# Decoder layer on eight cores: the feed-forward input projections by Strassen's seven products

## The chip, the cores and the metric

One Trainium2 chip runs the program on 8 cores. Every core takes one prompt sequence of 2048 tokens and 16 sample tokens; the cores exchange nothing. A core has TensorE (PE; its weight loads are PEld), VectorE (DVE), ScalarE (ACT), GpSimd (POOL) and SyncE (SP), and 16 DMA engines. The metric is the device time of the slowest core, in microseconds (us).

## The reference

One decoder layer: a half-step SwiGLU feed-forward, a gated mixer (depthwise convolution and pooling), a second half-step feed-forward. The part that is changed is the product of `h` and `w_in`:

```python
def swiglu(h, w_in, w_out):            # h (tokens, 1024), w_in (1024, 2*2816)
    gt, up = jnp.split(h @ w_in, 2, axis=-1)
    return (jax.nn.silu(gt) * up) @ w_out

# first half-step, and in the same way the second
h = x * (1 + sc1) + sh1
x = layer_norm(DN_ALPHA * x + FFN_RES * gt1 * swiglu(h, ffn1_w_in, ffn1_w_out), ln1_g, ln1_b)
```

## The kernel before, in words

Activations lie with channels on the partitions. A core's tokens form two groups: GA has 1044 columns (1024 prompt tokens, 16 sample tokens, 4 of padding), GB has 1024. A group's matmuls go in column tiles of 348 (three, GA) or 512 (two, GB). The order of stages is feed-forward 1 on GA and GB, mixer on GA and GB, feed-forward 2 on GA and GB. Each feed-forward has an input stage (`ffn_in`) and an output stage (`ffn_out`; for the last one `tail`).

`ffn_in` runs over 11 weight blocks and in each over two output chunks j of 128 hidden channels, 22 in all. For one j, PE makes the gate chunk in three PSUM banks and the up chunk in three others, each from 8 channel chunks times the column tiles. ACT takes Silu of the gate bank into `scr`, DVE multiplies it with the up bank into the bf16 `R`. In the first feed-forward of GA the first four j are made before the shift of h is known, and `finish_early` ends them later; the stage there has 18 j. Below, "chunk" means one j.

Weights come by DMAs that convert float32 to bf16. GpSimd issues them (they are queue q0, software_dynamic) into `ring`, four slots of 8 KB a partition, and each waits until PE has left the slot. All other DMAs go through SyncE (q1, hardware_dynamic).

Work of other stages is hung into `ffn_in` by `hook(j)` and by `bg.step`, one step of a generator: `gen_ln`, a layer norm in 10 steps after its statistics; `build_toep`, 32 masks for the convolution, made by DVE in `VS` and written to `tp_dr`; `ada_block`, the conditioning matmuls (1 MB of bf16 weights each); `sample_conv_state`, three DVE instructions on `sconvT`, which is loaded into `VS`.

Every instruction is recorded by `Sched.add` in program order, and each engine runs its own list in that order. A wait is set wherever an instruction reads or writes what another engine or a DMA touched before. So an instruction that waits holds up all that stands behind it on its engine. The line numbers of the profile are those of the helpers: L354 is every matmul of `mm`, L319 every `tt` (two tensors), L322 every `stt`, L315 every `act`, L303 every DMA.

## Time and profile before

| what | value |
|---|---|
| runs | 1558.19 us median of 3 (1556.72 to 1636.6) |
| profiled execution, slowest core | span 1559.8 us (cores 1550.0 to 1559.8); no other time of it is shown |
| PE busy | 1479.5 us, 95% of the span, 9252 instructions |
| PEld busy | 859.2 us, 55% |
| DVE busy | 695.6 us, 45%, 950 instructions |
| ACT busy | 483.4 us, 31%, 699 instructions |
| POOL busy | 133.9 us, 9%, 251 instructions |
| granted PE clock | 0.990 over the core's span |

Busy shares are means over stages with different limits. In the page's row of slices PE shows 9 tenths in almost all of the 40 slices, and the DMA engines show 9 in the first nine. A row of the windows view gives, for one stretch, its length, the busy time and the number of instructions of PE, PEld, DVE, ACT and POOL, then the granted clock (1.00 is the upper level, 2.4 GHz), the share of the 16 DMA engines and what they moved. In the views by line a row gives the count, then busy us and mean ns of one.

### The profile page before, as it was taken

What the parts mean: (1) busy time and instruction counts of PE and PEld (TensorE: products, weight loads), DVE (VectorE), ACT (ScalarE), POOL (GpSimd) and SP (SyncE); (2) the same over time, 40 slices, a digit from 0 to 9 for tenths busy, and PEclk for the clock granted to TensorE, in tenths of its full rate; (3) what the DMA queues carried; (4) which work ended last, traced back from release to release, by engine and by line L of the source; (5) the groups of instructions that cost most, each with busy time, mean ns of one, the idle gap of its engine ahead of it and who ended that gap; (6) DMA issues with size and microseconds to landing.
All of it is one profiled execution on the core that took longest, in us unless ns stands there. A gap on an engine that the chain in (4) does not pass through costs nothing.

```text
span 1559.8 us, 24566 instructions; the slowest of 8 cores (1550.0 to 1559.8 us)
## 1 busy us (share of the span) xinstructions
PE 1479.5 (95%) x9252; PEld 859.2 (55%) x9322; DVE 695.6 (45%) x950; ACT 483.4 (31%) x699; POOL 133.9 (9%) x251
## 2 busy tenths in 40 slices
PE   2899999999999999999998989999999999999995
...
GB/s 195 160 170 177 209 190 194 170 145 204 143 114 176 115 234 190 128 122 91 98 146 195 213 142 107 104 109 150 130 189 158 71 136 96 110 170 138 77 62 96
DMA packets 95013, 227.04 MB, mean 146 GB/s; under 512 B 10880, under 2 KB 36224, under 8 KB 94720
## 3 DMA queue, kind: packets, MB, share of 16 engines
...
q1 hardware_dynamic: 57216, 99.22, 20.6%
...
q8 instruction: 76, 1.25, 0.3%
...
## 4 chain that ended last, share of the span: by engine, by line
PE 84%; DMA 8%; DVE 3%; ACT 2%; issue 2%; SPq 1%; POOL 0%; DVEq 0%; ACTq 0%; POOLq 0%
PE ps L354 79%; DMA VS<-R 4%; PE ps L844 3%; DMA ring<-ffn_w_in 2%; SPq L303 1%; DVE VB L322 1%; PE ps L428 1%; DMA cwv<-tp_dr 1%; DMA XS<-tp_dr 1%; DVE hA L319 1%; ACT L315 1%; DVE R L319 0%; ACT rstd_sb L315 0%; PE ps L619 0%; ACT scr L315 0%
## 5 line engine op out<-in xcount | busy, mean ns | idle before, releaser
L354 PE MATMUL ps<-hB,ring 128*128 128x512 bf16 x2000 | 445.9, 381 | 9.6 <-ACT scr L315 4.0
L354 PE MATMUL ps<-R,ring 128*128 128x348 bf16 (+3 forms) x2558 | 430.5, 327 | 12.0 <-DMA ring<-ffn_w_in 10.7
L354 PE MATMUL ps<-hA,ring 128*128 128x348 bf16 x2880 | 433.7, 310 | 4.8 <-ACT scr L315 3.1
L354 PEld LDWEIGHTS ps<-hA,ring 128*128 128x128 bf16 x2880 | 278.0, 97 | 154.0 <-issue 6.1
L354 PEld LDWEIGHTS ps<-R,ring 128*128 128x128 bf16 x2570 | 248.6, 98 | 186.6 <-issue 12.7
L354 PEld LDWEIGHTS ps<-hB,ring 128*128 128x128 bf16 x2048 | 200.3, 98 | 248.1 <-issue 13.3
L319 DVE TENSOR_TENSOR R<-ps,scr 128x1024 bf16<-128x1024 f32 (+2 forms) x108 | 123.8, 1153 | 401.5 <-PE ps L354 357.3
L315 ACT ACTIVATE scr<-ps 128x1024 f32<-128x1024 f32 (+1 forms) x132 | 135.9, 1030 | 530.7 <-PE ps L354 527.1
L315 ACT ACTIVATE scr<-VB 128x1044 f32<-128x1044 f32 (+3 forms) x56 | 51.5, 919 | 314.9 <-DVE VB L322 120.8
L322 DVE SCALAR_TENSOR_TENSOR VB<-ps,modT,XS 128x1024 f32<-128x1024 f32 (+4 forms) x56 | 55.0, 983 | 95.1 <-PE ps L354 87.6
L319 DVE TENSOR_TENSOR VB<-VB,mean_sb 128x512 f32<-128x512 f32 (+4 forms) x90 | 82.2, 914 | 0.0
L303 POOL DMA_DIRECT2D ring<-ffn_w_in x88 | 46.9, 536 | 404.1 <-PE ps L354 389.8
L322 DVE SCALAR_TENSOR_TENSOR VB<-VB,pT,rstd_sb 128x1044 f32<-128x1044 f32 (+3 forms) x56 | 62.3, 1113 | 9.8 <-ACT rstd_sb L315 4.4
L315 ACT ACTIVATE VB<-VB,pT 128x1044 f32<-128x1044 f32 (+4 forms) x60 | 58.0, 971 | 11.3 <-DVE ts L319 5.0
L354 PE MATMUL ps<-VS,ring 128*128 128x348 bf16 (+1 forms) x318 | 58.6, 337 | 0.1
L319 DVE TENSOR_TENSOR R<-R 128x518 f32<-128x518 f32 (+6 forms) x68 | 51.3, 789 | 14.9 <-ACT R L315 6.2
L303 POOL DMA_DIRECT2D ring<-w_in x40 | 21.1, 528 | 415.1 <-PE ps L354 406.8
L322 DVE SCALAR_TENSOR_TENSOR scr<-scr,ps 128x1044 f32<-128x1044 f32 (+1 forms) x16 | 19.7, 1232 | 73.7 <-PE ps L354 73.7
L319 DVE TENSOR_TENSOR ts<-ps,modT 128x16 f32<-128x16 f32 x24 | 4.2, 173 | 108.4 <-PE ps L354 108.4
L844 PE MATMUL ps<-VS,XS 128*128 128x256 bf16 x432 | 50.4, 273 | 1.5 <-ACT scr L315 1.2
L303 POOL DMA_DIRECT2D ring<-ffn_w_out x53 | 29.0, 548 | 244.1 <-PE ps L354 226.0
L844 PEld LDWEIGHTS ps<-VS,XS 128*128 128x128 bf16 x432 | 42.1, 98 | 8.9 <-issue 2.5
(155 smaller groups left out, 813.9 us busy)
## 6 DMA issues: line engine op xcount, KB each, us to landing
ring<-ffn_w_in POOLq DMA_DIRECT2D x88, 512.0 KB, 10.8
ring<-w_in POOLq DMA_DIRECT2D x40, 512.0 KB, 8.5
...
ring<-w_ada POOLq DMA_DIRECT2D x32, 512.0 KB, 10.0
XS<-tp_dr SPq DMA_DIRECT2D x48, 288.0 KB, 4.7
tp_dr<-VS SPq DMA_DIRECT2D x32, 288.0 KB, 8.9
XS<-x_b SPq DMA_DIRECT2D x16, 512.0 KB, 8.5
VS<-R SPq DMA_DIRECT2D x128, 64.0 KB, 6.7
```

The costliest lines, as they stand in the source:

```text
L303: ins = e.dma_start(out=dst, in_=src, **kw)
L315: S.add("act", lambda e: e.activation(out=out, in_=in_, func=func, bias=bias, scale=scale), reads=[in_] + aps(bias, scale), writes=[out])
L319: S.add(eng, lambda e: e.tensor_tensor(out=out, in0=in0, in1=in1, op=op), reads=[in0, in1], writes=[out])
L322: S.add("dve", lambda e: e.scalar_tensor_tensor(out=out, in0=in0, scalar=scalar, in1=in1, op0=op0, op1=op1), reads=[in0, in1] + aps(scalar ...
L354: ins = e.matmul(o, lt, rt[:, c0:c0 + n], start=(i == 0), stop=(i == nk - 1))
L428: ins = e.matmul(ps[:, bank, m * 17:(m + 1) * 17], v[:, k, m * 128:(m + 1) * 128], cT[:, k, :], start=(k == 0), stop=(k == KC - 1))
L844: ins = e.matmul(ps[:, bk, t * NM:(t + 1) * NM], toep[gi % NTOEP][:, d * 128:(d + 1) * 128], GP[:, gi, GHAL - d:GHAL - d + NM], start=(d = ...
```

## The change

Each chunk's two products of 8 channel chunks are replaced by seven products of 4 channel chunks, each over half of the group's columns (512 in GB, 522 in GA as two tiles of 261). The token halves are the columns of a 2 by 2 block matrix B, the two halves of the 1024 channels its rows; gate and up rows and channel halves make the 2 by 2 matrix A. Sums of B (T1 to T4) are made once a stage, on DVE; T4 overwrites B12 in place. The four weight sums S1 to S4 of every pair (the gate and up chunk of one j, called q) are made into a ring slot, S1 and S3 on GpSimd, S2 and S4 on DVE. PE adds into a PSUM bank that ACT has copied in between, and the steps of pair q stand between those of pair q-1. Three ring slots instead of four hold weights of this stage. `gen_ln` steps are halved in three stages, `bg_steps` takes two of them in each fourth iteration; masks are built one a chunk from j=12 on and three per output chunk in `ffn_out`; conditioning blocks 4 to 8 are loaded into `XS` ahead of use, 13 to 15 move to the output projection of the first mixer.

```diff
-        def ffn_in(g, f, hook, b0=0):
...
+        class Quads:
+            def __init__(self, g, f, tbuf, widx, sidx, extra, b0=0):
...
+                self.B11, self.B12 = hh[:, 0:4, 0:H], hh[:, 0:4, H:2 * H]
+                self.B21, self.B22 = hh[:, 4:8, 0:H], hh[:, 4:8, H:2 * H]
...
+                self.sets = [0, 4, 2] if g.s else [0, 1, 3, 4, 5]
+                self.fset = 6 if g.s else 2
...
+            def tsum(self, *which):
+                T1, T2, T3 = self.T
+                for w in which:
+                    if w == 1:
+                        tt(T1, self.B12, self.B11, ALU.subtract)
+                    elif w == 2:
+                        tt(T2, self.B22, T1, ALU.subtract)
+                    elif w == 3:
+                        tt(T3, self.B22, self.B12, ALU.subtract)
+                    else:
+                        for k in range(4):
+                            tt(self.B12[:, k, :], self.B21[:, k, :], T2[:, k, :], ALU.subtract)
...
+            def ssum(self, q, *which):
...
+                    if w == 1:
+                        tt(s_(1), a(1, 0), a(1, 1), ALU.add, eng="pool")
+                    elif w == 2:
+                        tt(s_(2), s_(1), a(0, 0), ALU.subtract)
+                    elif w == 3:
+                        tt(s_(3), a(0, 0), a(1, 0), ALU.subtract, eng="pool")
+                    else:
+                        tt(s_(4), a(0, 1), s_(2), ALU.subtract)
...
+            def run(self, hook, bgs):
+                T1, T2, T3 = self.T
+                v3, pv3 = self.v3, self.pv3
+                for i in range(self.q0, self.nq + 1):
+                    q, p = i, i - 1
+                    new, old = q < self.nq, p >= self.q0
+                    if old:
+                        P = self.st[p]
+                        self.prod(P["a"], self.stile(p, 3), T3, False, False)
+                        P["u3"] = self.buf()
+                        act(v3(P["u3"]), pv3(P["a"]), AF.Copy)
+                    if new:
+                        N = self.st[q] = {"a": self.pset()}
+                        self.prod(N["a"], self.wtile(q, 0, 0), self.B11, True, False)
+                        N["s1"] = self.buf()
+                        act(v3(N["s1"]), pv3(N["a"]), AF.Copy)
+                    if old:
+                        tt(v3(P["u3"]), pv3(P["d"]), v3(P["u3"]), ALU.add)
+                    if new:
+                        self.ssum(q + 1, 1, 2)
+                        self.prod(self.fset, self.wtile(q, 0, 1), self.B21, True, True)
+                        tt(v3(N["s1"]), pv3(self.fset), v3(N["s1"]), ALU.add)
+                        act(N["s1"], N["s1"], AF.Silu)
...
+                    if old:
+                        self.prod(P["a"], self.wtile(p, 1, 1), self.B12, False, True)
+                        tt(v3(h0), pv3(P["a"]), v3(P["s1"]), ALU.mult)
+                    bg.step(bgs(i))
+                    if new:
+                        self.ssum(q + 1, 3)
+                        self.prod(N["a"], self.stile(q, 2), T2, False, False)
+                        N["u2"] = self.buf()
+                        act(v3(N["u2"]), pv3(N["a"]), AF.Copy)
+                    if old:
+                        self.prod(P["d"], self.stile(p, 4), self.B22, False, True)
+                        tt(v3(P["u2"]), pv3(P["d"]), v3(P["u2"]), ALU.add)
+                        act(P["u2"], P["u2"], AF.Silu)
+                        tt(h1, P["u2"], P["u3"], ALU.mult)
+                    if new:
+                        N["d"] = self.pset()
+                        self.prod(N["d"], self.stile(q, 1), T1, True, False)
+                        self.ssum(q + 1, 4)
+                    if old:
+                        hook(p)
+                        del self.st[p]
+                    if q % 2 == 0 and q > self.q0:
+                        self.load()
...
+            for k in range(10 + 3 * oc, min(13 + 3 * oc, NG)):
+                build_toep(k)
+            if oc % 2 == 0:
                 ada_block(9 + oc // 2)
+            if oc == 6:
+                q = qs[0] = Quads(GB, 0, thirds(xs_flat, 512), (1, 3, 2), 0, cwv_f)
+                q.load()
+                q.tsum(1, 2)
+                q.ssum(0, 1, 2)
...
+        qs[0].load()
+        qs[0].load()
+        qs[0].tsum(3, 4)
+        qs[0].ssum(0, 3, 4)
         scv = sample_loads(sconvT, 480)
...
         def hook_f1in_b(j):
-            bg.step(1)
-            if j < 8:
-                sample_conv_state(scv, j)
+            if j % 2 == 0 and j < 16:
+                sample_conv_state(scv, j // 2)
...
+        def bg_steps(i):
+            return 2 if i % 4 == 3 else 1
```

The first place is DVE in feed-forward 1 on GB. Before, one chunk with its hook and one layer-norm step is this (`R<-ps,scr` is the product of up and gate, `rstd_sb` the statistics, the last three rows the sample state):

```order
L319 TENSOR_TENSOR R<-ps,scr0 128x1024 [waits prog_pe,prog_act]
L319 TENSOR_TENSOR rstd_sb<-ps,rstd_sb 128x348 [waits prog_pe,prog_act]
L319 TENSOR_TENSOR VS<-VS,cws 128x480 [waits d_sx480,d_s_k]
L580 TENSOR_REDUCE ctx<-VS 128x16 [waits prog_dve]
L582 TENSOR_SCALAR ctx<-ctx,pT 128x16 [waits prog_dve]
```

Now one iteration, the fourth of the stage, is this (`ring<-ring` are S2 and S4; `R<-ps` and `R<-scr1` the two halves of the result):

```order
L319 TENSOR_TENSOR scr1<-ps,scr1 128x512 [waits prog_pe,prog_act]
L319 TENSOR_TENSOR ring<-ring 128x512 [waits prog_pool,d_w11,d_w10]
L319 TENSOR_TENSOR cwv<-ps,cwv 128x512 [waits prog_pe,prog_act]
L319 TENSOR_TENSOR R<-ps,scr0 128x512 [waits prog_pe]
L319 TENSOR_TENSOR VB<-VB,mean_sb 128x1044
L322 SCALAR_TENSOR_TENSOR VB<-VB,pT,rstd_sb 128x1044 [waits prog_dve]
L319 TENSOR_TENSOR scr1<-ps,scr1 128x512 [waits prog_pe]
L319 TENSOR_TENSOR R<-scr1 128x512 [waits prog_act]
L319 TENSOR_TENSOR ring<-ring 128x512 [waits d_w11]
L319 TENSOR_TENSOR VS<-VS,cws 128x480
L590 TENSOR_REDUCE ctx<-VS 128x16 [waits prog_dve]
L592 TENSOR_SCALAR ctx<-ctx,pT 128x16 [waits prog_dve]
```

One product per chunk has become five instructions on PSUM and `scr` and two weight sums, with the layer norm and the sample state among them.

The second place is SyncE where feed-forward 1 passes from GA to GB. Before, all masks (`tp_dr<-VS`) stand ahead of the loads of x for GB, and the sample state follows:

```order
L303 DMA tp_dr<-VS 128x1152 [waits prog_dve] x28
L303 DMA XS<-x_b 128x1024 [waits prog_act]
...
L303 DMA XS<-x_b 128x1024 [waits d_xi1,prog_act]
L303 DMA VS<-sconvT 128x8x480 [waits prog_pe,d_tw4,d_tw5,d_tw6,d_tw0,d_tw1,d_tw2,d_tw3]
L303 DMA xr1a<-VB 128x1044 [waits prog_act] x5
```

Now the last 16 masks stand directly ahead of it:

```order
L303 DMA XS<-x_b 128x1024 [waits d_xi0,prog_act]
L303 DMA XS<-x_b 128x1024 [waits d_xi1,prog_act]
L303 DMA tp_dr<-VS 128x1152 [waits prog_dve] x16
L303 DMA VS<-sconvT 128x8x480 [waits d_tw4,d_tw5,d_tw6,d_tw0,d_tw1,d_tw2,d_tw3]
L303 DMA xr1a<-VB 128x1044 [waits prog_act] x8
```

The load of the sample state waits for the last masks, of which the very last is built after the last matmul of the output stage.

The third place is DVE at the same passage, after the last matmul of `ffn_out` on GA. Before, the sums for the layer norm are followed by the first chunk's product. Now this stands there:

```order
L319 TENSOR_TENSOR hA<-hA,VB 128x1044 [waits prog_dve]
L319 TENSOR_TENSOR hA<-hA,scr1 128x1044 [waits prog_dve,prog_act]
L319 TENSOR_TENSOR VS<-mask_sb,cwv 128x1152 [waits d_tw3]
L319 TENSOR_TENSOR XS<-hB 128x2048
L319 TENSOR_TENSOR hB<-hB,XS 128x512 [waits prog_dve]
L319 TENSOR_TENSOR hB<-hB,XS 128x512 x3
L319 TENSOR_TENSOR ring<-ring 128x512 [waits d_w21,d_w01]
L319 TENSOR_TENSOR ring<-ring 128x512 [waits d_w01,prog_pool]
L319 TENSOR_TENSOR scr0<-ps,scr0 128x512 [waits prog_pe,prog_act]
```

A mask, T3, T4 in four pieces, S4 of pair 0 and S2 of pair 1 have come between the sums and the first instruction that frees a PSUM bank of the new stage.

## Rows read from the trace of the kernel before

**Rows 1.** The page, chain that ended last: its share of the span by engine.
```profile
PE 84%; DMA 8%; DVE 3%; ACT 2%; issue 2%; SPq 1%; POOL 0%; DVEq 0%; ACTq 0%; POOLq 0%
```

**Rows 2.** Windows view: input stage 1 GA, its output stage, input stages 1 GB, 2 GA, 2 GB.
```profile
73.00:204.60 131.60, 131.60 (x1025) 87.22 (x1022) 49.56 (x71) 23.76 (x26) 16.93 (x32) 1.00 0.96 184
204.60:287.00 82.40, 82.40 (x662) 54.86 (x662) 27.79 (x47) 16.57 (x15) 11.83 (x23) 1.00 0.98 190
287.00:441.00 154.00, 151.51 (x780) 70.39 (x792) 71.02 (x111) 48.24 (x49) 15.86 (x30) 1.00 0.88 159
1069.50:1229.00 159.50, 158.38 (x1117) 103.57 (x1118) 53.74 (x47) 49.09 (x47) 13.75 (x26) 1.00 0.71 134
1308.50:1469.00 160.50, 158.95 (x728) 72.42 (x742) 54.86 (x49) 39.88 (x42) 13.55 (x23) 1.00 0.63 125
```

**Rows 3.** Chain in order of time: start us, us, matmuls of 512, 256 and 348 columns.
```profile
458.41 0.86 PE ps L619 x4
...
593.93 3.94 PE ps L844 x36
597.88 3.56 PE ps L354 x24
```

**Rows 4.** View by line, shapes apart: DVE and ACT instructions like those added or moved.
```profile
L322 DVE SCALAR_TENSOR_TENSOR VB<-VB,pT,rstd_sb 128x1044 f32<-128x1044 f32 x24 | 31.3, 1305 | 5.0 <-ACT rstd_sb L315 2.6
...
L319 DVE TENSOR_TENSOR VB<-VB,mean_sb 128x1044 f32<-128x1044 f32 x24 | 29.7, 1237 | 0.0
...
L319 DVE TENSOR_TENSOR VB<-VB,mean_sb 128x512 f32<-128x512 f32 x40 | 27.4, 685 | 0.0
...
L315 ACT ACT_TABLE_LOAD x20 | 25.7, 1283 | 16.4 <-DVE rstd_sb L319 4.5 <-DMA cin<-c_all 3.1 <-PE ps L354 2.8
...
L319 DVE TENSOR_TENSOR VS<-mask_sb,cwv 128x1152 bf16<-128x1152 bf16 x32 | 22.7, 750 | 0.0
...
L315 ACT ACTIVATE scr<-VB 128x512 f32<-128x512 f32 x8 | 5.0, 630 | 36.9 <-DVE VB L322 31.6 <-DVE hB L319 5.3
...
L315 ACT ACTIVATE mean_sb<-ps 128x512 f32<-128x512 f32 x5 | 3.0, 592 | 6.9 <-PE ps L718 6.9
```

**Rows 5.** Timeline of DVE, feed-forward 1 passing to GB: start us, us, instruction.
```profile
286.92 1.30 DVE L322 SCALAR_TENSOR_TENSOR VB<-ps,modT,VB 128x1044 f32<-128x1044 f32 x1
...
288.41 1.24 DVE L319 TENSOR_TENSOR hA<-hA,VB 128x1044 f32<-128x1044 f32 x1
289.56 1.24 DVE L319 TENSOR_TENSOR hA<-hA,scr 128x1044 f32<-128x1044 f32 x1
...
295.71 0.65 DVE L319 TENSOR_TENSOR VS<-VS,cws 128x480 f32<-128x480 f32 x1
296.46 0.65 DVE L580 TENSOR_REDUCE ctx<-VS 128x16 f32<-128x480 f32 x1
297.22 0.23 DVE L582 TENSOR_SCALAR ctx<-ctx,pT 128x16 f32<-128x16 f32 x1
```

**Rows 6.** Timeline of DVE in `finish_early`; in brackets idle time, and what ended it.
```profile
90.17 1.28 DVE L322 SCALAR_TENSOR_TENSOR R<-mean_sb,mpv,scr 128x1024 bf16<-128x1024 f32 x1 [1.19 <-ACT scr L315]
```

**Rows 7.** Timeline of SyncE's queue: the load of the sample state is issued.
```profile
261.51 0.38 SPq L303 DMA_DIRECT2D VS<-sconvT  x1
```

**Rows 8.** DMA view, whole run: queue q1; then issues, KB, median us to landing.
```profile
q1 hardware_dynamic: 57216, 99.22, 20.6%
...
ring<-ffn_w_in POOLq DMA_DIRECT2D x88, 512.0 KB, 10.8
...
tp_dr<-VS SPq DMA_DIRECT2D x32, 288.0 KB, 8.9
...
VS<-sconvT SPq DMA_DIRECT2D x1, 1920.0 KB, 29.7
```

**Rows 9.** DMA view, 283 to 296 us: queue, packets, MB, share of 16 engines.
```profile
q0 software_dynamic: 560, 2.04, 98.1%
q1 hardware_dynamic: 96, 0.15, 5.6%
```

More of the change, by code:

```diff
@@ L342, in P3, with mm @@
             return ap.rearrange("p (t n) -> p t n", n=g.NB)
-        def mm(outs, lhs, rhs, nk, order=None, mid=None, i0=0, i1=None):
+        def mm(outs, lhs, rhs, nk, order=None, mid=None, i0=0, i1=None, first=True, last=True):
             order = list(range(nk)) if order is None else list(order)
@@ L353, in fn @@
                     for o, c0, n in outs:
-                        ins = e.matmul(o, lt, rt[:, c0:c0 + n], start=(i == 0), stop=(i == nk - 1))
+                        ins = e.matmul(o, lt, rt[:, c0:c0 + n], start=(first and i == 0), stop=(i == nk - 1), skip_group_check=not first)
                     return ins
@@ L361, in build_program, with ring_order, ring_set @@
         rctr = [0]
+        rslots = [0, 1, 2, 3]
+        def ring_order():
+            k = rctr[0] % len(rslots)
+            return rslots[k:] + rslots[:k]
+        def ring_set(order):
+            rslots[:] = order
+            rctr[0] = 0
         def wblock(src, n=SLOT, key=()):
-            s = rctr[0] % NSLOT
+            s = rslots[rctr[0] % len(rslots)]
             rctr[0] += 1
@@ L759, in gen_ln @@
                         xs[c] = v
-                        act(v, v, AF.Identity, bias=pv(bname, c))
                         dma("sp", "xo%d" % c, [(dst[c], v)], [v], [dk(dname, c)])
-                        h_main(g, c, v, mod, "act")
+                if halves:
+                    yield
+                if k < KC:
+                    v = chunk(VB, g, k)[:, r0:r0 + rn]
+                    stt(v, v, pv(gname, k), rs_, ALU.mult, ALU.mult)
+                if 0 <= c < KC and mod is not None:
+                    h_main(g, c, xs[c], mod, "act")
                 yield
@@ L777, in wpk, with mixer @@
             return ("wp_dr", 0, 1, 8 * h, 8 * h + 8)
-        def mixer(g, x1name, x1src):
+        def mixer(g, x1name, x1src, hook_wo):
             first = g is GA
@@ L1111, in build_program, with hook_f1in_a @@
         shift_bias(vs)
+        qa = Quads(GA, 0, thirds(h_flat["b"], 522), (0, 2, 3), 1, pw_f, 2)
+        qa.load()
+        qa.tsum(1, 2)
         early_keep(3)
-        ffn_in(GA, 0, hook_f1in_a, 2)
+        qa.ssum(qa.q0, 1, 2)
+        qa.tsum(3, 4)
+        qa.ssum(qa.q0, 3, 4)
+        qa.load()
+        qa.load()
+        def hook_f1in_a(j):
+            if 4 <= j < 8:
+                finish_early(j - 4)
+            if j == 4:
+                consts_early()
+            if j % 3 == 2 and j >= 5:
+                if j > 5:
+                    ada_block(4 + (j - 8) // 3, ada_xs)
+                if j < 20:
+                    ada_load(4 + (j - 5) // 3, ada_xs)
+            if j >= 12:
+                build_toep(j - 12)
+            if j == 20:
+                consts_late()
@@ L1145, in build_program @@
+        qs[0].run(hook_f1in_b, bg_steps)
         bg.drain()
@@ L1162, in build_program, with hook_wo_a, hook_wo_b @@
         bg.add(gen_ln(GB, "ln1_g", "ln1_b", 3, xr_d["b", 1], "xr1b"))
-        mixer(GA, "xr1a", xr_d["a", 1])
+        def hook_wo_a(oc):
+            if oc in (1, 3, 5):
+                ada_block(13 + oc // 2)
+        def hook_wo_b(oc):
+            if oc == 6:
+                q = qs[0] = Quads(GA, 1, thirds(VS, 522), (0, 1, 3), 2, pw_f)
+                q.load()
+                q.load()
+                q.tsum(1, 2)
+                q.ssum(0, 1, 2)
+        mixer(GA, "xr1a", xr_d["a", 1], hook_wo_a)
         bg.add(gen_ln(GA, "ln2_g", "ln2_b", 6, xr_d["a", 2], "xr2a"))
-        mixer(GB, "xr1b", xr_d["b", 1])
+        mixer(GB, "xr1b", xr_d["b", 1], hook_wo_b)
+        qs[0].load()
+        qs[0].tsum(3, 4)
+        qs[0].ssum(0, 3, 4)
         dma("sp", "o_s", [(gls_d[:, :], gls[:, :, :].rearrange("p c s -> p (c s)")),
@@ L1170, in build_program @@
             [gls[:, :, :], ups[:, :, :], ncp_sb[:, :, :, :], uhalo[:, :, :, :]], [])
-        bg.add(gen_ln(GB, "ln2_g", "ln2_b", 6, xr_d["b", 2], "xr2b"))
+        bg.add(gen_ln(GB, "ln2_g", "ln2_b", 6, xr_d["b", 2], "xr2b", halves=True))
+        ada_load(16, ada_xs)
         def hook_f2in_a(j):
-            bg.step(1)
             if j in (4, 9):
-                ada_block(16 + j // 9)
+                ada_block(16 + j // 9, ada_xs)
+                if j == 4:
+                    ada_load(17, ada_xs)
             if j == 16:
                 shift_state()
-        ffn_in(GA, 1, hook_f2in_a)
+        qs[0].run(hook_f2in_a, bg_steps)
         bg.drain()
@@ L1183, in build_program, with hook_f2out_a @@
         feed.fill()
-        ffn_out(GA, 1, 8, feeder(feed), lambda oc: None)
-        bg.add(gen_ln(GA, "ln3_g", "ln3_b", None, y_d["a"], "y_a"))
-        ffn_in(GB, 1, lambda j: bg.step(1))
+        def hook_f2out_a(oc):
+            if oc == 6:
+                q = qs[0] = Quads(GB, 1, [h_flat["a"][:, 6264:8352], xs_flat[:, 4176:6264], h_flat["a"][:, 2088:4176]],
+                                  (0, 1, 3), 2, pw_f)
+                q.load()
+                q.load()
+                q.tsum(1, 2)
+                q.ssum(0, 1, 2)
+        ffn_out(GA, 1, 8, feeder(feed), hook_f2out_a)
+        qs[0].load()
+        qs[0].tsum(3, 4)
+        qs[0].ssum(0, 3, 4)
+        bg.add(gen_ln(GA, "ln3_g", "ln3_b", None, y_d["a"], "y_a", halves=True))
+        qs[0].run(lambda j: None, bg_steps)
         bg.drain()
```

120 lines of the change are left out of this document (78 added, 42 removed).

## The prediction

> **What bounds the kernel now.** I read the chain that ended last first: PE holds 84% of it, DMA 8%, every other engine 3% or less [rows 1]. Then the windows of the five stages that the change touches [rows 2]. PE is busy for all of input stage 1 GA, and for all but 2.5, 1.1 and 1.5 us of the other three input stages; DVE works 49.6 to 71 us in stretches of 132 to 160. So only less PE work, or a new wait, moves the time. The same rows show what is nearly full beside PE: the DMA engines, 0.96 and 0.98 of the first two stretches, but 0.63 in the last. The granted clock is 1.00, the upper level, throughout. Last I looked for what the new instructions resemble: matmul lengths in the chain [rows 3], DVE and ACT durations [rows 4], and the passage from GA to GB [rows 5].
>
> **What goes: matmuls.** One matmul takes 0.86/4 = 0.215 us at 512 columns, 3.94/36 = 0.1094 at 256 and 3.56/24 = 0.1483 at 348 [rows 3]. A chunk of GB falls from 32 to 28 matmuls of 0.215, 6.88 to 6.02 us. A chunk of GA falls from 48 of 0.1483 (7.12) to 56 of 261 columns, 0.1094 x 261/256 = 0.1115 each, 6.25 us. The 256-column row is the nearest one, each matmul there loads its own weights too, so I take it as it stands. 44 x 0.86 + 40 x 0.87 = **-72.6 us**, all on the path.
>
> **What comes: DVE per pair.** Five float32 instructions on 512 elements at 0.69 us and two bf16 sums. For the sums no row has the size: 512 against 1044 elements give 1.04 ns an element and 0.15 fixed, the bf16 row (0.75 us at 1152) half the slope, so 0.42 us; the bounds are 0.33 (0.75 by length) and 0.69 (no faster than float32) [rows 4]. An instruction starts 0.09 us before the one ahead ends where it needs nothing of it [rows 5]. That makes 3.45 + 0.84 - 0.5 = 3.8 us. Between `u2 += d` and the last product DVE waits for ACT's Silu, 0.63 us [rows 4], with hops 0.7. So DVE needs **4.5 us a pair** (4.3 to 5.0), under PE's 6.02 and 6.25. ACT's share, three PSUM copies of 0.59 and two of 0.63, 3.0 us, and GpSimd's two sums are hidden as well: GpSimd arithmetic has no row, but between 0.42 and 1.24 us (a float32 DVE instruction of twice the size) two of them and one DMA issue stay under 3.1 us.
>
> What DVE has beside it takes the slack. A halved layer-norm step is 1.24 or 1.31 us [rows 4], 1.2 when overlapped, and 1.25 of them come per iteration: 6.0 us, even with PE on GB, hidden on GA. In input stage 1 GB the sample state (1.75 us from 295.71 to 297.45 [rows 5]) comes in every second of 16 iterations, and the layer norm's small sample instructions add 0.15 a step: four iterations need 4 x 4.5 + 5 x 1.35 + 2 x 1.75 = 28.2, 7.1 each against 6.02. That is 16.6 us, less some 2 that DVE may lag before PE's product into `d` waits for `u3 += d`: **+15**. In stage 1 GA `finish_early` adds its 1.28 and the 1.19 that DVE waits for ACT ahead of it [rows 6], with small ones 3.1 us, to four iterations: 7.6 against 6.25, less the same 2: **+4**.
>
> **Stage starts.** Before, DVE ends the sums for the layer norm 6.9 us after the last output matmul and nothing waits, since a chunk keeps PE busy for 7. Now mask, T3 (2048 bf16 elements, 1.2), T4 (1.4) and two weight sums (0.7) follow, and the first bank is freed after 11.5 us. PE has six products, 5.2 us, before it needs that: 6 us idle. Without the mask 5 to 5.5 in feed-forward 2, and 3 at the start of stage 1 GA. 19.5 less the 5 that stands there before: **+14.5**. The layer norm's statistics keep ACT for two table loads of 1.28 and two passes in one iteration; most falls into the same idle time, **+2**.
>
> **The sample state.** This is the added wait I trust least to be hidden. Before, its load was issued at 261.5, landed 29.7 us later [rows 7, 8] and was first read at 295.7. Now it waits for the last mask, built some 7.6 us after the last output matmul, which lands 8.9 us later [rows 8]: issued at +16.5. DVE wants it at the end of iteration 1, about +17. The nearest row for its landing is its own 29.7; the lower end is nothing. In these microseconds weight loads hold 98.1% of the engines and SyncE's queue 5.6% [rows 9], but only two blocks are left to load, so I take half, 14: **+13** (0 to 29). Behind the waiting instruction on DVE stands the next pair's `u3 += d`, and for that PE waits. On SyncE only layer-norm stores stand behind, which nobody wants soon.
>
> **Weights and masks.** A block has three slots, not four. It is issued when its slot is left, early in an iteration, and first summed some 15 us later; a landing takes 10.8 [rows 8]. Hidden, except at the start of stage 1 GA, where the second block is issued only when the early chunks end and is wanted 9 us later: 4, and 2 for the crowded queue there: **+6** (0 to 12). 22 of the masks move to the output stage of GA: 6.3 MB at 99.22 MB/(0.206 x 1559.8 us) = 0.31 MB/us [rows 8] are 20 us of engines that were 0.98 full [rows 2]. Seven mask buffers and the prefetched blocks cover most; three conditioning blocks less follow soon: **+4** (0 to 16). Those three cost PE the same in the mixer; waits for their loads there, and for the last pair at the end of each GA stage, **+5** (1 to 10).
>
> **Sum.** -72.6 + 15 + 4 + 14.5 + 2 + 13 + 6 + 4 + 5 = -9.1. The profiled execution's span is 1559.8, 1.6 above the median of the runs: 1559.8 - 9.1 = 1550.7, less 1.6, **1549 us**. By the bounds 1530 to 1570. About 2%, 1527 to 1589, is what a measurement of this kernel can tell from no change. Chance 0.45.
>
> **Rival, faster: the fixed waits hide.** If the sample state lands in time (0 for 13), the starts cost half (7), stage 1 GB's DVE excess half (8), weights 2, masks 0 and mixers 3, the sum is -72.6 + 8 + 4 + 7 + 2 + 2 + 3 = -46.6: **1512** (1500 to 1530). For it: the DMA share falls to 0.88 in stage 1 GB even with three conditioning blocks that now leave it [rows 2]. Against: these are waits in program order, which nothing reorders. Chance 0.25.
>
> **Rival, slower: DVE and GpSimd stand in each other's way.** GpSimd's two sums of a pair come together: S1 is released by the last product of an iteration, S3 by the next product. If DVE instructions with two SBUF inputs cannot run beside them, only `u2 += d` (0.69, one input in PSUM) and the 0.7 of waiting for ACT lie free next to them, so a pair loses up to 2 x 1.24 - 1.4 = 1.1 us. It decides from the first tenth on GB, where DVE with a layer norm is even with PE, and from 0.25 us on GA. 16 iterations of stage 1 GB lose 18, 18 of stage 2 GA 6.0 + 1.1 - 6.25 each, 15, 19 of stage 2 GB 1.1 each, 20, four of stage 1 GA 4: +57, **1606** (1580 to 1620). No row of before can show it, since GpSimd does no arithmetic there. Against it: at 0.42 us a sum nothing is lost. Chance 0.24. The Trainium skill speaks for it: SBUF — State Buffer, "Who interferes with whom", says that a VectorE instruction with two SBUF inputs and a GpSimd instruction that reads SBUF exclude each other for a whole instruction. GPSIMD Engine Reference, "Performance versus the Vector engine", has 4497 ns for an addition of 2048 elements, by estimate 1.1 us for 512, with which the rival would give 1590; no run here shows either yet.
>
> **Rival: the shorter products do not run at full rate.** 588 products now begin with a wait each; at 0.1 us of PE for one, 59 us come back: **1600**. Against it: the 36-matmul groups of 256 columns begin with waits and show none. Chance 0.06.
>
> **Numbers.** Faster by over 2%: 0.22 of the fast rival and 0.05 of the forecast's lower end, 0.27. Slower by over 2%: 0.19 of the port rival, 0.04 of the last, 0.02 of the forecast, 0.25. The rest, 0.48, lies within. 1505 to 1605 holds eight in ten.
>
> **What would show it.** In the windows after: stage 1 GB near 165 us with DVE over 130, stage 2 GB near 140 with PE at full; if 2 GB stays near 155, DVE is held, and its two-SBUF sums must show longer durations or idle ended by POOL. A wait of `VS<-VS,cws` for DMA of over 5 us shows the sample state. Wrong would be: no such wait, 261-column matmuls over 0.115 us, or stage 1 GA bound by weight loads.

## The result, and the profile after

The changed kernel takes **1682.9 us** (median of 4 runs, 1656.9 to 1696.8) against 1557.5 for the kernel before beside it: slower, ratio 1.070 with an interval of 1.063 to 1.078, and outside the predicted range. The ratio leaves out executions in which one die ran at a lower clock; it puts the changed kernel at 1.070 x 1557 = 1667 us, and the runs below are compared by such ratios, 0.01 being 15.6 us.

The profiled execution took 1656.9 us, its span is 1655.4, 95.6 over that of before. The page of the changed kernel: busy time, granted clock by slices, chain of waits.

```profile
PE 1450.1 (88%) x9466; PEld 875.4 (53%) x9466; DVE 1022.0 (62%) x1482; ACT 644.4 (39%) x1035; POOL 353.3 (21%) x412
...
PE   1889998677789999999988999995899897888995
...
PEclk9899999899999999999999999997999898999998
...
PE 66%; DMA 12%; DVE 9%; ACT 6%; issue 6%; POOL 0%; SPq 0%; DVEq 0%; ACTq 0%; POOLq 0%
```

PE held 84% of the chain before [rows 1], now 66%. Its busy time fell by 29 us (1479.5 before) and not by 73: where PE waits, the clock is granted at less than the upper level, and the work behind is longer.

Windows of the changed kernel, the same stages as in [rows 2], then the mixers between (us, PE, PEld, DVE, ACT, POOL busy, clock, DMA share, GB/s): input stage 1 GA, output stage of GA, input stage 1 GB, mixers, input stages 2 GA and 2 GB.

```profile
70.10:216.80 146.70, 127.10 (x1234) 104.59 (x1232) 107.75 (x164) 57.69 (x97) 60.55 (x63) 0.95 0.75 126
216.80:310.10 93.30, 84.86 (x658) 55.22 (x657) 44.14 (x68) 17.75 (x16) 14.33 (x25) 0.96 0.99 216
310.10:499.50 189.40, 142.64 (x622) 58.81 (x620) 153.35 (x246) 89.44 (x136) 72.82 (x69) 0.96 0.52 110
581.70:1121.70 540.00, 523.14 (x3261) 309.72 (x3259) 328.89 (x449) 239.47 (x415) 37.16 (x69) 0.99 0.65 150
1121.70:1309.50 187.80, 152.38 (x1302) 124.10 (x1300) 136.10 (x186) 91.20 (x134) 70.13 (x70) 0.92 0.60 120
1388.00:1557.40 169.40, 143.16 (x624) 60.70 (x622) 132.70 (x182) 80.36 (x128) 69.31 (x67) 0.95 0.47 97
```

The stages are cut here at the last matmul of the stage ahead. Cut so, the windows of before and of three runs told below give, in us (one core each: the slowest, for "no GpSimd sums" core 1; "late pairs" is the last form of them):

| stage | before | after | no GpSimd sums | and no layer norm | late pairs |
|---|---|---|---|---|---|
| input 1 GA | 133.8 | 146.7 | 131.3 | 130.9 | 133.7 |
| output 1 GA | 80.9 | 93.3 | 94.4 | 95.8 | 81.0 |
| input 1 GB | 157.8 | 189.4 | 177.8 | 162.3 | 154.1 |
| input 2 GA | 160.3 | 187.8 | 173.2 | 158.5 | 152.7 |
| input 2 GB | 153.7 | 169.4 | 157.4 | 146.2 | 146.8 |

All the loss lies in these five. The cores of one execution differ: over the eight of the changed kernel 1 GA takes 142 to 147 us and 2 GA 179 to 188, so a few us in one cell show nothing. Three things are to be seen.

**GpSimd and VectorE exclude each other.** Lines of the changed kernel, by shape (count, busy us, mean ns, idle before):

```profile
L319 DVE TENSOR_TENSOR ring<-ring 128x512 bf16<-128x512 bf16 x168 | 122.5, 731 | 13.1 <-POOL ring L319 13.1
L319 DVE TENSOR_TENSOR scr<-ps,scr 128x512 f32<-128x512 f32 x106 | 72.3, 683 | 9.9 <-PE ps L354 5.7 <-ACT scr L315 3.8
L319 DVE TENSOR_TENSOR R<-scr 128x512 bf16<-128x512 f32 x26 | 23.5, 904 | 24.1 <-ACT scr L315 24.1
L319 POOL TENSOR_TENSOR ring<-ring 128x512 bf16<-128x512 bf16 x168 | 222.2, 1333 | 377.0 <-PE ps L354 291.8 <-DMA ring<-ffn_w_in 68.5 <-DVE scr L319 6.4
```

A weight sum on VectorE lasts 0.42 us in the median, the forecast's value, and up to 1.38; `R<-scr`, two SBUF inputs, 0.90 where [rows 4] have 0.69 for such a shape. `scr<-ps,scr`, one input in PSUM, is not longer at all. One moment at the start of input stage 1 GB, timeline:

```profile
311.16 3.37 POOL L319 TENSOR_TENSOR ring<-ring 128x512 bf16<-128x512 bf16 x3
311.33 3.24 DVE L319 TENSOR_TENSOR ts<-VB,ts 128x16 f32<-128x16 f32 x1
```

An addition of 16 elements lasts as long as GpSimd's three sums in a row; VectorE doesn't get in between them. The Trainium skill, SBUF — State Buffer, "Who interferes with whom", has this rule (two SBUF inputs against a GpSimd read, for a whole instruction), and the trace agrees. A copy of 16 elements with one input, 0.18 us in the changed kernel, is stopped too, here at the same start in the run below without layer norm and sums (the first two pairs keep theirs):

```profile
297.57 3.37 POOL L319 TENSOR_TENSOR ring<-ring 128x512 bf16<-128x512 bf16 x3
298.74 2.25 DVE L330 COPY VB<-ts 128x16 f32<-128x16 f32 x1
```

**The stage starts.** The first 40 us of input stages 1 GB, 2 GA and 2 GB, product matmuls alone (us, PE, PEld, clock, DMA share, GB/s), of before and then of after:

```profile
286.20:326.20 40.00, 35.77 (x163) 16.20 (x167) 1.00 0.80 128
1069.60:1109.60 40.00, 37.80 (x253) 24.05 (x251) 1.00 0.55 106
1308.40:1348.40 40.00, 38.42 (x175) 17.19 (x177) 1.00 0.49 92
```

```profile
310.10:350.10 40.00, 21.36 (x82) 8.41 (x81) 0.83 0.65 137
1121.70:1161.70 40.00, 20.36 (x145) 15.74 (x143) 0.74 0.41 68
1388.00:1428.00 40.00, 24.95 (x87) 9.74 (x85) 0.79 0.27 50
```

A matmul takes 0.2157 us at 512 columns (28 of a pair in 6.04 us, below), 0.1136 at 261 (56 in 6.36, below) and 0.1483 at 348 [rows 3]. So before loses 4.8, 2.5 and 2.3 us there. After, 82 x 0.2157, 145 x 0.1136 and 87 x 0.2157 us of work leave 22.3, 23.5 and 21.2: **67 us**. The start of 2 GA, timeline:

```profile
1121.54 1.97 PE L354 MATMUL ps<-hA,ring 128*128 128x261 bf16 x16
...
1125.76 1.27 DVE L322 SCALAR_TENSOR_TENSOR VB<-ps,modT,XS 128x1024 f32<-128x1024 f32 x1
...
1128.09 3.75 DVE L319 TENSOR_TENSOR hB<-hB,scr 128x1024 f32<-128x1024 f32 x1
1128.48 2.26 POOL L319 TENSOR_TENSOR ring<-ring 128x512 bf16<-128x512 bf16 x2
...
1134.03 1.23 DVE L319 TENSOR_TENSOR VS<-hA 128x2088 bf16<-128x2088 bf16 x1
1135.37 1.45 DVE L319 TENSOR_TENSOR hA<-hA,VS 128x522 bf16<-128x522 bf16 x4
1136.74 0.75 DVE L319 TENSOR_TENSOR ring<-ring 128x512 bf16<-128x512 bf16 x2
1137.41 0.70 DVE L319 TENSOR_TENSOR scr<-ps,scr 128x522 f32<-128x522 f32 x1
...
1138.25 0.59 PE L851 MATMUL ps<-hB,ones_bf 128*128 128x512 bf16 x1 [14.74 <-DVE scr L319]
```

PE does two products, and then the layer norm's statistics stand in its order, into the bank that holds `f`. VectorE reads that bank 15.9 us after PE began, behind the sums of the stage ahead (one of 3.75 us, held by GpSimd), T3, T4 and two weight sums. In 1 GB and 2 GB PE does two products as well, and the statistics wait 9.2 and 7.5 us for the sums of the stage ahead.

**The layer norm beside the pairs** is the third; only runs without it tell its price.

### The profile page after: what moved, and what is told of

Same layout as the page of the kernel before. It is cut to its first block, busy times and chain, and to the rows that moved or that the text cites. A ratio compares the mean times of both kernels' runs of the same rounds, so it can differ in the third digit from the quotient of the medians.

```text
span 1655.4 us, 27887 instructions; the slowest of 8 cores (1629.6 to 1655.4 us)
## 1 busy us (share of the span) xinstructions
PE 1450.1 (88%) x9466; PEld 875.4 (53%) x9466; DVE 1022.0 (62%) x1482; ACT 644.4 (39%) x1035; POOL 353.3 (21%) x412
## 4 chain that ended last, share of the span: by engine, by line
PE 66%; DMA 12%; DVE 9%; ACT 6%; issue 6%; POOL 0%; SPq 0%; DVEq 0%; ACTq 0%; POOLq 0%
PE ps L354 61%; DMA ring<-ffn_w_in 5%; PE ps L982 3%; ACT scr L315 2%; DMA ring<-w_ada 2%; DVE scr L319 2%; DMA VS<-R 2%; DVE ring L319 2%; DMA ring<-w_in 1%; ACT VB L315 1%; DVE VB L322 1%; DMA cwv<-tp_dr 1%; DVE R L319 1%; DMA ring<-ffn_w_out 1%; PE ps L438 1%
## 5 line engine op out<-in xcount | busy, mean ns | idle before, releaser
L354 PE MATMUL ps<-hB,ring 128*128 128x512 bf16 (+1 forms) x1776 | 373.1, 359 | 24.9 <-DVE scr L319 7.0
L354 PE MATMUL ps<-hA,ring 128*128 128x261 bf16 (+2 forms) x2416 | 355.7, 300 | 30.7 <-ACT scr L315 21.2
L319 POOL TENSOR_TENSOR ring<-ring 128x512 bf16<-128x512 bf16 x168 | 222.2, 1333 | 377.0 <-PE ps L354 291.8
L315 ACT ACTIVATE scr<-ps 128x512 f32<-128x512 f32 (+3 forms) x251 | 169.9, 678 | 229.7 <-PE ps L354 215.2
L315 ACT ACTIVATE scr<-scr 128x512 f32<-128x512 f32 (+1 forms) x134 | 84.9, 634 | 195.2 <-DVE scr L319 194.3
L319 DVE TENSOR_TENSOR scr<-ps,scr 128x512 f32<-128x512 f32 (+1 forms) x203 | 139.6, 688 | 32.0 <-PE ps L354 17.8
L354 PE MATMUL ps<-VS,ring 128*128 128x261 bf16 (+2 forms) x848 | 131.7, 305 | 19.4 <-ACT scr L315 7.0
L319 DVE TENSOR_TENSOR ring<-ring 128x512 bf16<-128x512 bf16 x168 | 122.5, 731 | 13.1 <-POOL ring L319 13.1
L354 PE MATMUL ps<-XS,ring 128*128 128x512 bf16 x352 | 92.9, 390 | 28.1 <-ACT scr L315 23.1
L354 PEld LDWEIGHTS ps<-VS,ring 128*128 128x128 bf16 x848 | 83.3, 100 | 58.5 <-issue 23.8
L303 POOL DMA_DIRECT2D ring<-w_in x40 | 21.2, 532 | 368.7 <-PE ps L354 360.1
L319 DVE TENSOR_TENSOR R<-ps,scr 128x512 bf16<-128x512 f32 (+3 forms) x93 | 67.4, 732 | 37.3 <-PE ps L354 22.9
## 6 DMA issues: line engine op xcount, KB each, us to landing
XS<-x_b SPq DMA_DIRECT2D x16, 512.0 KB, 14.5
```

The lines of the kernel that those rows point to most:

```text
L303: ins = e.dma_start(out=dst, in_=src, **kw)
L315: S.add("act", lambda e: e.activation(out=out, in_=in_, func=func, bias=bias, scale=scale), reads=[in_] + aps(bias, scale), writes=[out])
L319: S.add(eng, lambda e: e.tensor_tensor(out=out, in0=in0, in1=in1, op=op), reads=[in0, in1], writes=[out])
L354: ins = e.matmul(o, lt, rt[:, c0:c0 + n], start=(first and i == 0), stop=(i == nk - 1), skip_group_check=not first)
```

## The experiments

**GpSimd's sums.** All four on VectorE:

```diff
-                        tt(s_(1), a(1, 0), a(1, 1), ALU.add, eng="pool")
+                        tt(s_(1), a(1, 0), a(1, 1), ALU.add)
...
-                        tt(s_(3), a(0, 0), a(1, 0), ALU.subtract, eng="pool")
+                        tt(s_(3), a(0, 0), a(1, 0), ALU.subtract)
```

> All four weight sums of a pair on VectorE; GpSimd only issues DMAs. The changed kernel has a profiled span of 1655 us. Theory A (shared access to SBUF: a VectorE instruction with two SBUF inputs and a GpSimd sum keep each other out): GpSimd's sums go, VectorE's sums fall from a mean of 0.73 us to 0.42, the float32 sums of two SBUF tiles back to about 0.70, VectorE's busy time stays near 1020 us (168 sums of 0.42 more, 70 us, against some 75 of stretching less), but in one piece without waits: 1585 to 1620 us. Theory B (VectorE waits for GpSimd's S1 ahead of S2, nothing is shared): the waits go, durations stay: 1620 to 1645. Theory C (copies out of PSUM stand on ScalarE behind the layer norm's passes): no change, 1650 to 1665. Theory D (VectorE simply has too much work beside the layer norm): 70 us more of it, 1665 to 1700.

Measured 1.046 (1.043 to 1.049), 1628 us: 38 less than after, though VectorE has 168 sums more. By shape:

```profile
L319 DVE TENSOR_TENSOR ring<-ring 128x512 bf16<-128x512 bf16 x336 | 139.5, 418 | 19.4 <-DMA ring<-ffn_w_in 10.4 <-DVE ring L319 0.5
...
L319 DVE TENSOR_TENSOR R<-scr 128x512 bf16<-128x512 f32 x26 | 18.0, 692 | 22.0 <-ACT scr L315 22.0
```

Twice the sums take 17 us more than half of them beside GpSimd. Durations go back as theory A says; the time is 8 us above its range.

Next, S1 and S3 written for the first two pairs of a stage alone:

```diff
                 for w in which:
+                    if w in (1, 3) and q > self.q0 + 1:
+                        continue
```

> Leaves out part of the computation: S1 and S3 are written by GpSimd only for the first two pairs of each stage, later pairs read these old tiles. All that GpSimd's sums cost is gone, and VectorE has no more work than in the changed kernel. Theory A (shared access to SBUF): VectorE's sums at 0.42 us, VectorE's busy time down by some 75 us to about 950, 1560 to 1600 us. Theory B (waiting for S1 alone): busy time of VectorE as it is, time 1580 to 1620. Theory C (order on ScalarE): 1640 to 1660. Theory D (VectorE's load): 1640 to 1660. What stays over 1525 (1559.8 less the 73 us of matmuls, plus some 38 us of stage starts) is waits for DMA, for ScalarE and a lower granted clock.

1.035 (1.029 to 1.041), 1608 us. GpSimd's two sums cost 0.035, **55 us** (by the intervals some 15 us more or less). It misses theory A's 1560 to 1600: as much again is left over the kernel before, with neither sum nor stretching.

S2 without S1, so that nothing on VectorE waits for GpSimd:

```diff
-                        tt(s_(2), s_(1), a(0, 0), ALU.subtract)
+                        tt(s_(2), a(1, 0), a(0, 0), ALU.subtract)
```

> S2 is taken from two weight tiles (one term left out of it), so VectorE no longer waits for GpSimd's S1; GpSimd's two sums and everything else stay. Theory A (shared access to SBUF): the sums still meet, VectorE's mean for them stays over 0.6 us, 1640 to 1660 us. Theory B (waiting for S1): 1590 to 1620. Theories C and D: within 10 us of the changed kernel.

1.067 (1.062 to 1.072), no change beyond the intervals, and VectorE's sums at 0.75 us: waiting for S1 isn't it. Last, GpSimd as busy but reading nothing:

```diff
-                        tt(s_(1), a(1, 0), a(1, 1), ALU.add, eng="pool")
+                        [mset(s_(1), 0.02, eng="pool") for _ in range(3)]
```

(and S3 likewise)

> Leaves out S1 and S3: in place of each sum GpSimd fills the tile with a constant, three times over, so that it is as busy or nearly, but reads nothing from SBUF. If GpSimd's reading is what keeps VectorE out (theory A), VectorE's sums go back to 0.42 us, its sums of two float32 tiles to 0.70, and the time to that of the run without the sums, 1600 to 1620 us. If any work of GpSimd's on SBUF does, VectorE's sums stay over 0.6 us and the time at 1640 to 1665.

1.029 (1.026 to 1.032), 1602 us, as without sums:

```profile
L319 DVE TENSOR_TENSOR ring<-ring 128x512 bf16<-128x512 bf16 x168 | 69.9, 418 | 6.0 <-POOL ring L333 4.6 <-DMA ring<-ffn_w_in 1.3
...
L319 DVE TENSOR_TENSOR R<-scr 128x512 bf16<-128x512 f32 x26 | 18.0, 693 | 23.9 <-ACT scr L315 23.9
```

```profile
L333 POOL MEMSET ring<- 128x512 bf16 x504 | 261.3, 525 | 282.6 <-PE ps L354 208.3 <-PE ps L438 17.4 <-DVE scr L319 15.9
```

GpSimd is busy for 261 us with fills, longer than with its sums, and no VectorE sum lasts over 0.426. So it is GpSimd's reading of SBUF that excludes. The Trainium skill's page named above says that an instruction that only writes does not; the trace agrees. Not all of the 55 us is exclusion, though: near the end of 2 GA one sum waits 12.4 us for its weight block, VectorE 7.4 for that sum and PE 7.0 behind it, on four of the eight cores, the slowest among them. Fills wait for no block.

**The layer norm.** Its step put at an iteration's end, behind the second half's products and their Silu:

```diff
-                    bg.step(bgs(i))
                     if new:
                         self.ssum(q + 1, 3)
...
                         self.ssum(q + 1, 4)
+                    bg.step(bgs(i))
                     if old:
                         hook(p)
```

> The layer norm's step is put at the end of an iteration, behind the copy of u2 out of PSUM and the second Silu, instead of ahead of them; same work. Theory C (ScalarE's order): TensorE's waits for ScalarE's copies (about 66 us in the four input stages) fall by half and the time by 25 to 40 us, 1615 to 1635. Theories A, B and D: the step only moves to another place of a full queue, 1645 to 1670.

1.092 (1.084 to 1.099): slower by 0.021. No theory said so; why stays open. Theory C's gain did not come. Then its arithmetic left out, with GpSimd's sums and without:

```diff
-                ln_stats(g, c0, n)
+                if not halves:
+                    ln_stats(g, c0, n)
...
-                    tt(v, v, ms, ALU.subtract)
+                    if not halves:
+                        tt(v, v, ms, ALU.subtract)
```

(the scaling, the bias and `rstd_of` likewise)

> Leaves out part of the computation: the arithmetic of the three layer norms that run inside the input stages (statistics, subtraction, scaling, bias); their stores and the modulation stay. GpSimd's sums stay. If what is lost is the crowding of VectorE and ScalarE by the layer norm (theory D, with theory C in it), the time falls by 60 to 90 us from 1657, to 1567 to 1597. If it is the shared access to SBUF alone (theory A, 50 us as far as the run without GpSimd's sums shows), VectorE has room for the stretching now and about 40 us come back: 1610 to 1625. If it is the stage starts (theory E: TensorE idles while VectorE ends the previous stage's sums and the T tiles) and the lower clock after them, under 20 us: 1640 to 1660.

> Leaves out both: the arithmetic of the three layer norms in the input stages, and S1 and S3 after the first two pairs of each stage. The run without the sums alone took 1608 us. Theory D: 1510 to 1550, and TensorE full in all four input stages from some 15 us after their start. Theory E (starts, the clock after them, loads): 1580 to 1600. The difference to the run that leaves out the layer norms alone is what GpSimd's sums cost where VectorE has room: under 15 us if they cost only by filling VectorE, 40 or more if GpSimd's stretching (its sums reach TensorE late) counts by itself.

1.027 (1.020 to 1.034) and 1.007 (1.003 to 1.011). The layer norm costs 0.044, 68 us, beside GpSimd's sums and 0.028, 43 us, without them; GpSimd's sums 55 us beside the layer norm and 0.020, 31 us, without. So 24 of the 99 us are the two together, with some 20 either way by the four intervals. But with neither, the kernel is still 0.007 over the one before, which does its layer norms. The stage starts, as above, of that run:

```profile
296.50:336.50 40.00, 26.25 (x96) 10.04 (x95) 0.79 0.94 195
1078.80:1118.80 40.00, 27.69 (x214) 22.14 (x212) 0.83 1.02 203
1315.80:1355.80 40.00, 30.47 (x130) 12.94 (x128) 0.91 0.50 103
```

By the same count 19.3, 15.7 and 12.0 us are lost there, 47 of the 67, and behind it the stages run nearly full. What holds PE there, in 1 GB:

```profile
303.38 0.60 ACT L315 ACTIVATE scr<-ps 128x512 f32<-128x512 f32 x1 [1.18 <-DVE hA L319]
304.12 3.57 PE L354 MATMUL ps<-XS,ring 128*128 128x512 bf16 x8 [5.91 <-ACT scr L315]
310.31 0.63 ACT L315 ACTIVATE scr<-scr 128x512 f32<-128x512 f32 x1 [6.33 <-DVE scr L319]
310.84 0.58 ACT L315 ACTIVATE scr<-ps 128x512 f32<-128x512 f32 x1
311.56 1.86 PE L354 MATMUL ps<-XS,ring 128*128 128x512 bf16 x4 [3.87 <-ACT scr L315]
```

The third product waits for ScalarE's copy of `s1`, and the copy until VectorE's sums of the stage ahead have left `scr`. The fifth waits for the copy of `u2`, which stands on ScalarE behind the Silu of `s1`, and that behind VectorE's addition of `f`. The two waits are 5.9 and 3.9 us here, 9.2 and 3.1 in 2 GA, 5.9 and 3.6 in 2 GB. The norm begun two iterations later, on the run with all sums on VectorE:

```diff
-                    bg.step(bgs(i))
+                    bg.step(bgs(i) if i > self.q0 + 1 else 0)
```

> The run with all sums on VectorE (1628 us), with the layer norms in the input stages begun two iterations later. There TensorE waits 12.7, 5.3 and 4.8 us for VectorE ahead of the layer norm's statistics at the stage starts, and 3 to 6 us more for ScalarE in the next iterations. If the statistics cost that, by standing in iteration 0 behind VectorE's late sums, the time falls by 10 to 20 us, to 1608 to 1618. If VectorE's queue at the start is what TensorE waits for anyway (its first bank is freed no earlier), the wait moves to a product and the time stays within 6 us of 1628.

1.044 (1.042 to 1.046) against 1.046: within 6 us. Stage 2 GA, where the statistics stood in the bank of `f`, takes 172 to 174 us over the cores, against 172 to 177 without the delay; the other two gain nothing. VectorE's queue holds the start, not the statistics' place.

**Clock and loads.** Matmuls that nobody reads, in PE's idle time at three starts:

```diff
+                    if i == self.q0:
+                        self.fill(nfill)
                     bg.step(bgs(i))
```

> Adds matmuls that nobody reads (36, 100 and 28) in iteration 0 of the last three input stages, ahead of the layer norm's statistics, where TensorE idles 9.2, 14.7 and 7.5 us in the changed kernel. If the lower granted clock after these starts (0.50 to 0.79 in the first 20 us) comes of the idling, it stays at 1.00 in the next two stretches of 10 us, and the time falls by 5 to 12 us; if it does not, the time is within 5 us of the changed kernel, or up to 8 us longer where the added matmuls outlast the wait.

1.064 (1.060 to 1.067): about 11 us less, but the intervals overlap. In 2 GA the first 10 us are granted 1.00 (0.80 in after) and the next 0.86 (0.52): the lower clock there does come of idling. (In 1 GB the added matmuls came late, and the first 10 us stay at 0.74.) The stage shows no gain: 179 to 187 us over the cores, 179 to 188 in after. Conditioning blocks 5 to 12 not loaded:

```diff
-                if j < 20:
-                    ada_load(4 + (j - 5) // 3, ada_xs)
+                if j == 5:
+                    ada_load(4, ada_xs)
...
-                ada_block(9 + oc // 2)
+                ada_block(9 + oc // 2, mul=False)
```

> Leaves out part of the computation: conditioning blocks 5 to 8 are multiplied with the weights of block 4 (4 MB less loaded in input stage 1 GA), blocks 9 to 12 are neither loaded nor multiplied (4 MB and 4 us of TensorE less in the output stage of GA). In the changed kernel input stage 1 GA takes 146.7 us and the output stage of GA 93.3, against 134.6 and 82.4 before. If transfers are what holds these two stages (theory F), GA's input stage falls to 130 to 136 and its output stage to 79 to 83, together 20 to 30 us, and the time to 1630 to 1640. If input stage 1 GA is held by the shared access to SBUF as the others are (the run without GpSimd's sums has 131 there), it stays within 4 us, the output stage falls by 5 to 14, and the time to 1645 to 1660.

The output stage falls from 93.3 to 78.5 us, 4 of it work left out; input stage 1 GA takes 141 to 142 over the cores, against 142 to 147. The whole, 1.065 (1.059 to 1.071), gains less, and its interval overlaps. The loads hold the output stage; GA's input stage is held by GpSimd more (131.3 without its sums).

**Pairs where nothing else runs.** The kernel before, with plain chunks and the layer norm first, then pairs (`ffn_mix`: `B2A` = 5 blocks as in `ffn_in`, then `Quads.run` from there with every sum on VectorE); so in stages 1 GB and 2 GB:

```diff
-            bg.step(1)
+            bg.step(1 if j in (0, 7) or j > 8 else 2)
...
-        ffn_in(GA, 1, hook_f2in_a)
+        ffn_mix(GA, 1, hook_f2in_a, B2A, thirds(VS, 522), pw_f, hook_f2in_a, lambda i: 0)
```

> The kernel before, with the seven products only late in three stages, after the layer norm is over: 8 of 22 chunks of input stage 1 GB, 12 of 2 GA, 12 of 2 GB, all sums on VectorE; the layer norm runs in the plain chunks ahead, two steps a chunk in feed-forward 2. Stage 1 GA and the conditioning blocks 4 to 12 are as before. 20 chunks less 0.86 us and 12 less 0.87 are 27.6 us off TensorE. If the losses of the changed kernel come of the layer norm beside the pairs, of GpSimd and of the stage starts, as theories A, D and E say, none of them is here, and with 1 to 2 us at each passage the time is 1530 to 1540. If the pairs themselves hold VectorE or ScalarE (copies of PSUM late even without a layer norm), 32 pairs give back most of it: 1550 to 1565.

0.999 (0.997 to 1.000): nothing won, the time of the second theory, but not by its reason: the pairs run at full rate. Its timeline in stage 2 GA, the passage and then two steady iterations:

```profile
1142.28 1.24 DVE L319 TENSOR_TENSOR VS<-hA 128x2088 bf16<-128x2088 bf16 x1
1142.51 1.97 PE L354 MATMUL ps<-hA,ring 128*128 128x261 bf16 x16 [1.57 <-DVE R L319]
1143.43 1.62 DVE L319 TENSOR_TENSOR ring<-ring 128x512 bf16<-128x512 bf16 x4
...
1144.97 1.45 DVE L319 TENSOR_TENSOR hA<-hA,VS 128x522 bf16<-128x522 bf16 x4
...
1147.19 0.69 DVE L319 TENSOR_TENSOR scr<-ps,scr 128x522 f32<-128x522 f32 x1
...
1149.26 1.51 PE L354 MATMUL ps<-VS,ring 128*128 128x261 bf16 x8 [2.64 <-ACT scr L315]
```

```profile
1177.23 2.88 PE L354 MATMUL ps<-hA,ring 128*128 128x261 bf16 x24
...
1183.59 2.88 PE L354 MATMUL ps<-hA,ring 128*128 128x261 bf16 x24
```

A pair takes 6.36 us. 12 of them win 12 x (7.12 - 6.36) = 9 us, and the passage gives 4.4 us of idle and a clock of 0.83 for 10 us back: T3, four sums and T4 stand ahead of `s1 += f` on VectorE. They were put elsewhere. In a first form a conditioning block took a slot of the pairs in 1 GB, so that a weight block was overwritten before its pairs read it and the stage took 181 to 188 us: 1.010 in all, and 1.013 with S1 and S3 on GpSimd, though its 2 GB fell to 146.7. The next form (also with another bank for the first product, 10 pairs instead of 8 in 1 GB, that block earlier, and copies of states in DRAM behind chunk 14):

```diff
-                        self.ssum(q + 1, 1, 2)
+                        if old:
+                            self.ssum(q + 1, 1, 2)
...
+                        if not old:
+                            self.tsum(4)
+                            self.ssum(q + 1, 1, 2)
...
-                        q.tsum(1, 2)
-            q.tsum(3)
-            q.ssum(q.q0, 1, 2, 3, 4)
+                        q.tsum(1, 2, 3)
+                        q.ssum(q.q0, 1, 2, 3, 4)
...
-            q.tsum(4)
```

> As e13_smooth_passage, with two loads put right: conditioning block 15 comes while stage 1 GB is still plain (there it took a slot out of the pairs' rotation), and the copy of the states in DRAM, which in stage 2 GA ran at the passage and delayed the third weight block, waits for pair 14. The passage is open in three stages now. Stage 2 GB 146 to 147 us again (152.7 with the unsmoothed passage), stage 2 GA 151 to 154 (159.0), stage 1 GB 147 to 150 (158.8): 1534 to 1542 us against 1555 before. If the passage is not what kept the gain, stage 2 GA and stage 1 GB stay over 156 and the time over 1546.

0.992 (0.991 to 0.993), 1543 us, faster than both kernels. 2 GB takes 146.8, as expected; 1 GB with 154 misses 147 to 150, and 2 GA takes 154 to 160 over the cores, 159.9 on the slowest. Its copies of states, moved on into stage 2 GB:

```diff
-            dma("sp", "sshift", [(ncs_d[:, :, :], sconv[:, 1:30, :]), (nps_d[:, :, :], spool[:, 1:15, :])], [hid(GA, 14)], [])
+            dma("sp", "sshift", [(ncs_d[:, :, :], sconv[:, 1:30, :]), (nps_d[:, :, :], spool[:, 1:15, :])], [hid(GB, 2)], [])
```

> As e15_smooth, with the two copies of states in DRAM (1.9 and 0.9 MB on SyncE's queue) moved from stage 2 GA to stage 2 GB, where the DMA engines are busy 0.54. If the copies delay the pairs' weight blocks in stage 2 GA (theory F: transfers), its wait of 4.2 us and the low clock behind it go, the stage falls from 159.9 us to 151 to 154 and the time to 1535 to 1539. If something else holds it, it stays within 2 us of 159.9, and the time at 1541 to 1545.

0.989 (0.987 to 0.992). The three stages with pairs, and two pairs of 2 GB:

```profile
285.40:439.50 154.10, 147.96 (x785) 67.91 (x796) 110.85 (x199) 67.81 (x88) 16.22 (x30) 1.00 0.85 152
1067.60:1220.30 152.70, 150.85 (x1218) 113.59 (x1219) 100.10 (x149) 72.95 (x94) 14.27 (x27) 1.00 0.63 122
1298.80:1445.60 146.80, 142.40 (x649) 64.30 (x661) 98.79 (x149) 62.28 (x88) 10.83 (x20) 1.00 0.68 131
```

```profile
1382.47 2.75 PE L354 MATMUL ps<-hB,ring 128*128 128x512 bf16 x12
...
1388.51 2.75 PE L354 MATMUL ps<-hB,ring 128*128 128x512 bf16 x12
```

Stage 2 GA takes 153 to 154 us on all eight cores, as theory F says, at a clock of 1.00. The time does not follow: the median is 1543 again, not 1535 to 1539, and the intervals of the two ratios overlap. And S1 and S3 on GpSimd again, in the form ahead of that move:

> As e15_smooth, with S1 and S3 on GpSimd: 34 pairs, no layer norm beside them. If GpSimd's sums cost only where VectorE is full, within 6 us of e15_smooth; if meeting them makes VectorE late by itself, 17 to 37 us over it. The flawed pair of runs before differed by 5 us.

1.001 (1.000 to 1.002), 14 us over its pair: between the two theories. Stage 2 GB loses 1 us only, on every core, for 12 pairs that meet 24 sums. 1 GB loses 3 to 6, and 2 GA takes 163 to 168 against 154 to 160: there, on the slowest core, GpSimd's queue also waits 27 us for two blocks, with the next loads behind it, and PE 8.7 behind a sum.

## Why the prediction was wrong

- **GpSimd's sums, put at nothing: the step that failed most.** The sum takes "GpSimd's two sums" as hidden; they cost 55 us. The slower rival, 0.24, has the mechanism (fills instead of sums, 1602 us). That its +57 is the 55 measured is in part luck: it had 18, 15, 20 and 4 us in 1 GB, 2 GA, 2 GB and 1 GA, the table has 12, 15, 12 and 15, and its base was 1549 where the runs have 1608. A sum lasts 1.16 us in the median, inside the bounds of 0.42 to 1.24.
- **Stage starts, 14.5 + 2, the other step that failed.** It said that the first bank is freed 11.5 us after the last output matmul and that "PE has six products, 5.2 us, before it needs that". PE had two, since the layer norm's statistics stand third in its order, and in 2 GA the bank was read after 15.9; without the statistics it had four, and the third already waited, as the rows of the run with neither show. The starts lose 67 - 9.6 = 57 us more than before, 37 of them with neither layer norm nor GpSimd's sums. The low clock behind them had no term.
- **DVE's load, +15 + 4.** "Hidden on GA", "even" on GB: the layer norm costs 43 us even without GpSimd's sums, 17 of it in the starts (64.1 us lost there without the sums, 47.0 without both) and 24 behind them: 12 in 1 GB, where 15 was forecast, and 6 each in 2 GA and 2 GB, where nothing was. Which wait carries it there is not shown.
- **Matmuls, -72.6.** 56 x 0.1136 = 6.36 us a chunk of GA, not 6.25; 6.04 on GB. 40 x 0.76 + 44 x 0.84 = 67.4: right within 6 us, and the rival of the short products (0.06) falls.
- **Sample state, +13.** No such wait shows: the load is issued at 325.3 and lands in 8.0 us, where half of 29.7 was taken, and the first `VS<-VS,cws` starts at 337.1 with no idle time ahead of it. Where VectorE comes sooner, in the run without layer norm and sums, it does wait, 3.9 us, and PE 4.0 behind it.
- **Weights, +6; masks and conditioning, +4 (0 to 16).** Input stage 1 GA without GpSimd's sums takes 131.3 us; by the terms 133.8 - 15.7 + 3 + 4 + 6 = 131.1. The output stage loses 12.4, in the range, mis-sized in the sum.
- **Mixers and ends, +5:** the mixers got 3 us shorter. Two small sums are loose: 4 x 1.35 - 2 is 3.4, not 4, and 19 x 1.1 is 21, not 20.
- The sign named for a held VectorE, 2 GB staying near 155 with longer sums, came, and worse: 169.4.

The pieces (-67.4, starts 57, GpSimd behind the starts and in 1 GA 50, layer norm 24, 1 GA 11, output stage 12, mixers and head -5, other 7) make 89 of the 95.6 us; they are read from single cores.
